# Prompt FoX with the values stationary in column halves, probabilities normalised before their transposes, and the sample-state loads issued by GpSimd

## The chip, the cores and the metric

The kernel runs on one core of one Trainium2 chip. The metric is the device time of one execution, in microseconds (us). A core has five engines with queues of their own: TensorE (PE, with its weight loads shown as PEld), VectorE (DVE), ScalarE (ACT), GpSimd (POOL) and SyncE (SP). Each runs its instructions in the order in which they stand in the program, and waits at semaphores for the others. Sixteen DMA engines move the transfers that SP, ACT and POOL issue.

## The reference, cut to what matters

One layer of a hybrid decoder, for a prompt of 512 tokens and for 8 sequences with 4 new tokens each. Two branches read one input projection. Branch A is a gated DeltaNet (GDN) behind a short causal convolution. Branch B is forgetting attention (FoX): softmax attention with a decay term. After both come gates, an output projection, a layer norm, and a mixture of 64 experts, which takes the larger part of the time. The change touches FoX for the prompt and the order of some transfers in the GDN stage.

```python
def one_block(args):                       # FoX, 128 queries of 8 heads
    qc, fc, pc = args
    s = jnp.einsum('bqhd,bkhd->bhqk', qc, k) * scale + jnp.transpose(fc, (0, 2, 1))[..., None] - fk
    s = jnp.where(pc[:, None] >= pos[None, :], s, -jnp.inf)
    p = jax.nn.softmax(s, axis=-1)
    return jnp.einsum('bhqk,bkhd->bqhd', p, v)
...
def step(s, xs):                           # GDN, 64 tokens of a chunk
    w1c, w2c, qgc, aqkc, kdc, glc = xs
    u = w1c - jnp.einsum('bhck,bhkv->bhcv', w2c, s)
    o = jnp.einsum('bhck,bhkv->bhcv', qgc, s) + jnp.einsum('bhij,bhjv->bhiv', aqkc, u)
    s = glc[..., None, None] * s + jnp.einsum('bhck,bhcv->bhkv', kdc, u)
    return s, o
```

In the GDN a triangular system has to be solved for each chunk first. The 32 sample rows run through the same recurrence token by token.

## The kernel before, in words

The program is a row of blocks, and all engines meet at the end of each. Three of them matter here.

**Prompt FoX** (lines 773 to 931). A job j is a pair (t, h): 128 queries t, head h, and keys up to block t, so that the work grows from one key block (t = 0, jobs 0 to 7) to four (t = 3, jobs 24 to 31). A job goes round the engines: PE makes the scores (`scores`, L784 to L787, two heads at a time, three jobs ahead), DVE adds the causal mask and takes the maxima (`maxima`, L875 and L876), ACT takes the exponentials with their row sum (`exponentials`, L906), PE transposes the probabilities (`prob_transposes`, L801), ACT copies them to SBUF (L922), and PE multiplies them with the values (L826): the transposed probabilities (128 x 128) are the stationary operand, 64 columns of values move, and the product stands with one query to a partition. Once the eight heads of a t are there, DVE normalises them (`normalise`, L866 and L868), PE transposes the four blocks (`out_transposes`, L793), and ACT copies them (`take_oT`, L898).

Between these steps lies the work of the GDN branch. In each iteration PE does half of an input projection (L668, eight matmuls of 272 columns), so that every four jobs, a group m = j // 4, give one more block of 128 channels. ACT copies it (`conv_in`, L711 to L716), DVE runs the four taps of the convolution over the block of the group before (`conv_part`, one tap in each job: L751 to L754, then L756 and L757), ACT takes a tanh (`conv_tanh`, L729 and L730), DVE finishes the gate (`conv_gate`, L736 and L737), PE transposes (`conv_rows`, L693), and DVE copies the rows (`take_rows`, L763).

**GDN** (lines 1371 to 1781). For each t of four, DVE forms a triangular matrix (L1519, L1520). Its blocks of 16 x 16 go to memory and back in another layout through SP's queue (`store_key_blocks`, L1689; `load_key_blocks`, L1694). DVE inverts the blocks there (`block_inverses`, L1530 to L1532), and the inverses go back the same way (`move_block_inverses`, L1699 and L1703) to `levels` on PE (L1415). Then come the states (L1466 to L1474 on PE, L1552 to L1555 on DVE). PE fills its waits with pieces of later projections (L1205, L1210), whose weights SP loads in slabs of 2 MB (`load_later`, L227; `send_later(j)` waits until the slab before in that buffer has been used). SP issues in the order of its program: slab 3, six loads of the sample state (L1681 to L1683), key blocks of t = 0, slab 4, and so on. POOL runs the recurrence of the sample rows on its own from L1746 to L1770, and then stores its state and outputs (L1774 to L1778) and loads the weights of branch B (L1781).

The functions around the change:

Of the kernel before, what the change touches and what calls it, by code (L numbers as in the profile page):

```python
# [12 lines left out]
P = 128  # L13
# [94 lines left out]
def build(nc, A, O):  # L108
# [489 lines left out]
    probT = [at(T1 + 10496 + 512 * i, PT, P) for i in range(2)]  # L598
    o_rows = at(T2 + 1400, W)
# [3 lines left out]
    o_norm, oT_mm, oT_sb = Tick(nc, "o_normalised"), Tick(nc, "oT_in_psum"), Tick(nc, "oT_copied")  # L603
# [170 lines left out]
    with nc.Block() as block:  # L774
        @block.tensor
        def _(pe):
# [12 lines left out]
            def out_transposes(t):  # L789
                pe.wait_ge(o_norm.sem, t + 1)  # L790
                out = open_bank(pe, ("oT", t), RING)
                for cc in range(CW):
                    mm = nc.tensor.transpose(out[:, cc * P:(cc + 1) * P], o_rows[:, cc * P:(cc + 1) * P], ident)  # L793
                close_bank(("oT", t), mm)

            def prob_transposes(j):
                pe.wait_ge(s_exp.sem, j + 1)
# [15 lines left out]
            for j, (t, h) in enumerate(JOBS):  # L813
# [6 lines left out]
                if j % 4 == 2 and m >= 2:  # L820
                    conv_rows(pe, m - 2, RING)
                pe.wait_ge(pT_sb.sem, j + 1)
                if t and h == 0:
                    pe.wait_ge(o_norm.sem, t)
                for s in range(t + 1):
                    mm = nc.tensor.matmul(bank[4][:, h * HD:(h + 1) * HD], probT[j % 2][:, s, :],  # L826
                                          v_tm[:, s, h * HD:(h + 1) * HD], start=s == 0, stop=s == t)
                pv_mm.inc(mm)
                if t and h == 3:
                    out_transposes(t - 1)  # L830
            keep_warm(bank[0][:, 0:P], 4)
            out_transposes(PT - 1)
            keep_warm(bank[0][:, 0:P], 6)
# [24 lines left out]
        def _(dve):  # L858
            step = chained(dve, vch)

            def normalise(t):
                dve.wait_ge(pv_mm.sem, H * (t + 1))
                if t:
                    filled(dve, ("oT", t - 1))
                cols = slice(H * t, H * t + H)
                step(nc.vector.reciprocal(rinv[:, cols], rsum[:, cols]))  # L866
                src = bank[4].ap().rearrange("p (h d) -> p h d", h=H)
                o_norm.inc(nc.vector.tensor_tensor(o_rows.rearrange("p (h d) -> p h d", h=H), src,  # L868
                                                   rinv[:, cols].unsqueeze(2).to_broadcast([P, H, HD]), ALU.mult))
# [9 lines left out]
            for j, (t, h) in enumerate(JOBS):  # L879
                if t == 0 or h != 1:  # L880
                    maxima(j)
# [2104 lines left out]
```

## Time and profile before

| | |
|---|---|
| median of 3 runs | 1532.11 us (1530.42 to 1545.51) |
| the profiled execution | 1546.38 us, of which the span of the trace is 1544.6 us |
| busy share of the span | PE 90%, DVE 36%, ACT 19%, POOL 20% |
| mean granted TensorE clock | 0.948 of full speed |
| moved by DMA | 358.53 MB, mean 232 GB/s |
| GDN, t = 3, on the span's clock | SP issues the last block inverses from 609.29 to 612.92; POOL issues the state stores from 579.35, the weights of branch B at 600.17 us |
| end of GDN | the next block's first transfer is issued at 644.03 us |

The profile cuts the span into 40 slices of 38.6 us:

```profile
PE   5999999999959997889978799999899999999966
DVE  2001465452723464445876334311111111111138
POOL 5000000000259992000044101211111111111000
PEclk8899999999989998989978899999999999999988
DMA  9411310222463435374001879999999999999575
```

A digit is the busy share of a slice in tenths, and PEclk is the granted clock. Prompt FoX lies in slices 4 to 7, the GDN stage in slices 11 to 16, and the experts from slice 22 on. In the rows of a timeline the columns are start, duration, engine, line, operation, the tensors, the shape and the count; a bracket at the end says how long the engine had been idle and what ended that. A row of busy time per stretch has the stretch and its length, the busy us and instructions of PE, PEld, DVE, ACT and POOL, and then the granted clock, the DMA share and GB/s. A row of a group of instructions ends with busy us, mean ns of one, and the idle time before them.

### The profile page before, as it was taken

The numbers are of one execution on the slowest core, as the hardware profiler recorded it, in microseconds if no ns is written. First come the engines' busy times: TensorE is split into PE (matmuls) and PEld (weight loads), VectorE is DVE, ScalarE is ACT, GpSimd is POOL, SyncE is SP. The second block draws the span as 40 slices with busy tenths as digits, with TensorE's granted clock in tenths as the row PEclk, the third lists the DMA queues.
The fourth block names the chain that finished last, engine by engine and source line by source line (L and its number), as shares of the span: only waits on it lengthen the run. The fifth ranks groups of instructions, "written<-read, shape, count | busy, mean of one in ns | idle before, by whom it ended". The sixth has DMA issues, their size and how long they took to land. (4 is left out here: it accounts for less than half of the span.)

```text
span 1544.6 us, 22271 instructions
## 1 busy us (share of the span) xinstructions
PE 1391.6 (90%) x8654; PEld 796.7 (52%) x8654; DVE 563.7 (36%) x1296; ACT 294.3 (19%) x678; POOL 306.7 (20%) x328
## 2 busy tenths in 40 slices
PE   5999999999959997889978799999899999999966
PEld 3876777664647775776444334443344333433322
DVE  2001465452723464445876334311111111111138
ACT  1002333443313221211112001111111111111121
POOL 5000000000259992000044101211111111111000
PEclk8899999999989998989978899999999999999988
DMA  9411310222463435374001879999999999999575
GB/s 340 160 55 39 108 57 0 74 78 96 148 169 132 138 134 165 133 286 176 34 28 31 338 315 391 410 406 420 422 406 399 408 420 377 416 411 421 208 302 235
DMA packets 114980, 358.53 MB, mean 232 GB/s; under 512 B 37203, under 2 KB 39379, under 8 KB 88755
## 3 DMA queue, kind: packets, MB, share of 16 engines
q1 hardware_dynamic: 89910, 303.43, 51.0%
q0 software_dynamic: 15520, 39.17, 6.5%
q10 hardware_dynamic: 9446, 14.51, 2.7%
q8 instruction: 70, 1.15, 0.3%
q14 instruction: 34, 0.28, 0.0%
HBM read 331.49 MB, written 38.15 MB: 239 GB/s over the span
## 5 line engine op out<-in xcount | busy, mean ns | idle before, releaser
L2127 PE MATMUL bank<-arena 128*32 128x512 f32 (+2 forms) x1536 | 335.5, 616 | 22.5 <-DMA arena<-in_w_up 22.5
L2127 PEld LDWEIGHTS bank<-arena 128*32 128x32 f32 (+2 forms) x1536 | 119.1, 138 | 206.4 <-issue 205.2
L2135 PE MATMUL bank<-arena 128*32 128x512 f32 (+2 forms) x768 | 168.6, 598 | 0.7 <-DVE arena L2882 0.7
L2114 POOL DMA_INDIRECT expert_rows<-arena x46 | 46.5, 1010 | 486.5 <-PE bank L2120 419.7
L2876 DVE TENSOR_TENSOR arena<-arena,bank 128x256 f32<-128x256 f32 x46 | 19.4, 421 | 323.9 <-ACT arena L2530 323.9
L1210 PE MATMUL bank<-arena 128*128 128x272 f32 x512 | 130.1, 407 | 2.9 <-DMA arena<-in_w_in 2.2
L438 PE MATMUL bank<-arena 128*128 128x272 f32 x480 | 114.5, 401 | 4.5 <-DVE arena L1996 2.1
L1210 PEld LDWEIGHTS bank<-arena 128*128 128x128 f32 x512 | 96.7, 195 | 29.8 <-issue 5.9
L2135 PEld LDWEIGHTS bank<-arena 128*32 128x32 f32 (+2 forms) x768 | 55.0, 134 | 110.3 <-issue 109.4
L438 PEld LDWEIGHTS bank<-arena 128*128 128x128 f32 x480 | 93.0, 194 | 25.4 <-DVE arena L1996 3.0
L668 PE MATMUL bank<-arena 128*128 128x272 f32 x384 | 100.5, 406 | 0.0
L455 PE MATMUL bank<-arena 128*128 128x512 f32 (+3 forms) x304 | 89.6, 455 | 0.5 <-DVE arena L2664 0.5
L2530 ACT ACTIVATE arena<-bank 128x256 f32<-128x256 f32 x46 | 17.6, 383 | 347.4 <-PE bank L2127 347.4
L2888 DVE COPY arena<-bank 128x512 f32<-128x512 f32 x46 | 31.8, 691 | 126.9 <-PE bank L2135 126.9
L668 PEld LDWEIGHTS bank<-arena 128*128 128x128 f32 x384 | 70.4, 193 | 14.0 <-issue 1.7
L455 PEld LDWEIGHTS bank<-arena 128*128 128x128 f32 (+1 forms) x304 | 48.5, 200 | 40.3 <-issue 38.9
L2592 POOL DMA_INDIRECT expert_lists<-arena x34 | 32.7, 963 | 150.8 <-DVE arena L2718 141.6
L2536 ACT COPY arena<-bank 128x512 f32<-128x512 f32 x46 | 27.0, 587 | 152.5 <-PE bank L2135 152.5
L2120 PE MATMUL bank<-arena 128*128 128x128 f32 x368 | 49.5, 279 | 7.2 <-DMA arena<-h_rows,arena 7.2
L2110 POOL DMA_INDIRECT arena<-h_rows,arena x46 | 47.1, 1023 | 38.8 <-DVE arena L2054 19.6
L1735 POOL MEMSET arena<- 64x128 f32 x2 | 0.4, 199 | 254.3 <-POOLq L1252 254.3
L2120 PEld LDWEIGHTS bank<-arena 128*128 128x128 f32 x368 | 43.3, 145 | 8.4 <-issue 8.4
(482 smaller groups left out, 1804.2 us busy)
## 6 DMA issues: line engine op xcount, KB each, us to landing
arena<-in_w_gate SPq DMA_DIRECT2D x64, 1024.0 KB
arena<-in_w_up SPq DMA_DIRECT2D x64, 1024.0 KB
arena<-in_w_down SPq DMA_DIRECT2D x64, 1024.0 KB, 15.4
arena<-in_w_ada SPq DMA_DIRECT2D x12, 2048.0 KB, 9.2
arena<-in_w_in SPq DMA_DIRECT2D x11, 2048.0 KB, 9.0
arena<-expert_rows SPq DMA_DIRECT2D x8, 2048.0 KB, 25.5
gate_logits<-arena ACTq DMA_DIRECT2D x16, 272.0 KB, 3.6
arena<-gate_logits SPq DMA_DIRECT2D x8, 544.0 KB, 5.4
```

Source lines behind the costliest of these rows:

```text
L438: mm = nc.tensor.matmul(pair[i][:, 0:HALF], w[:, k, m * P:(m + 1) * P], rhs[:, k, i * HALF:(i + 1) * HALF], start=k == 0, stop=k == kt - 1)
L455: mm = nc.tensor.matmul(out, lhs[:, k, t * P:t * P + n], w[:, k, cols], start=k == 0, stop=k == kt - 1)
L668: mm = nc.tensor.matmul(out[:, 0:HALF], w[:, k, (m % 4) * P:(m % 4 + 1) * P], hT[:, k, half * HALF:(half + 1) * HALF], start=k == 0, stop= ...
L1210: mm = nc.tensor.matmul(out[:, 0:HALF], w[:, k, m * P:(m + 1) * P], hT[:, k, half * HALF:(half + 1) * HALF], start=k == 0, stop=k == KD - 1)
L2110: return nc.gpsimd.indirect_dma_start(out=into, out_offset=None, in_=h2_d, in_offset=bass.IndirectOffsetOnAxis(ap=rows, axis=0), bounds_ch ...
L2114: return nc.gpsimd.indirect_dma_start(out=y_d, out_offset=bass.IndirectOffsetOnAxis(ap=rows, axis=0), in_=of, in_offset=None, bounds_check ...
L2120: mm = nc.tensor.transpose(bank[half][:, k * P:(k + 1) * P], of[:, kk * P:(kk + 1) * P], ident)
L2127: mm = nc.tensor.matmul(out[rows].rearrange("p (a n) -> p a n", a=2), x[:, k, rows], gate_up_slot(n)[:, :, k, :], start=k == 0, stop=k == ...
L2135: mm = nc.tensor.matmul(out[rows, :], h[:, k, rows], down_slot(n)[:, k, 512 * half:512 * half + 512], start=k == 0, stop=k == 1)
L2536: nc.scalar.copy(Yb[u % RY][:, 0:512], bank[5][:, :]).then_inc(y_a.sem, 1)
L2592: scat.inc(nc.gpsimd.indirect_dma_start(out=list_rows, out_offset=bass.IndirectOffsetOnAxis(ap=adi[:, t, k:k + 1], axis=0), in_=tokval[:, ...
L2888: nc.vector.tensor_copy(Yb[u % RY][:, 512:D], bank[6][:, :]).then_inc(y_v.sem, 1)
```

## The change

In prompt FoX the operands of the last product change places. The values of a head (128 x 64) are stationary and 128 columns of transposed probabilities move, so the product comes out transposed. Two heads are done together in odd iterations, one in the lower and one in the upper 64 partitions of the output, that is, in the two column halves of the array. The output transposes go, and ACT copies the product as it stands. Because the queries now lie along the free axis, DVE normalises the probabilities themselves, per job and before PE transposes them: a reciprocal of one column, and a scaling of 128 x 128(t + 1). In every fourth job this stands right behind the maxima, and otherwise behind the tap of the convolution. `take_rows` moves from the end of a group to the first job of the next. `probT` has three buffers.

In the GDN stage POOL issues the six loads of the sample state, ahead of its multiplications of z, where SP issued them behind slab 3. SP issues slab 11 behind the last key blocks and not ahead of them. POOL stores the sample outputs first, and the new state only after the last block inverses have come back.

```diff
@@ -595,12 +595,11 @@
 
 
     prob = [at(T1 + 9472 + 512 * i, PT, P) for i in range(2)]
-    probT = [at(T1 + 10496 + 512 * i, PT, P) for i in range(2)]
-    o_rows = at(T2 + 1400, W)
+    probT = [at(a, PT, P) for a in (T1 + 10496, T1 + 11008, T2 + 1400)]
     KV = [at(a, 2 * NPG, W) for a in (T2 + 2000, T2 + 4048, X0 + 13696)]
     s_mm, s_max, s_exp = Tick(nc, "scores_product"), Tick(nc, "scores_max"), Tick(nc, "probs_done")
     pT_mm, pT_sb, pv_mm = Tick(nc, "probsT_in_psum"), Tick(nc, "probsT_copied"), Tick(nc, "values_product")
-    o_norm, oT_mm, oT_sb = Tick(nc, "o_normalised"), Tick(nc, "oT_in_psum"), Tick(nc, "oT_copied")
+    p_norm, oT_sb = Tick(nc, "probs_normalised"), Tick(nc, "oT_copied")
     NKV = len(KV)
     kv_load = [Tick(nc, f"pages_loaded{i}") for i in range(NKV)]
     JOBS = [(t, h) for t in range(PT) for h in range(H)]
@@ -786,15 +785,8 @@
                 s_mm.inc(nc.tensor.matmul(even, E8_all[low, h, :], nF_all[low, 0:n], start=False, stop=True))
                 s_mm.inc(nc.tensor.matmul(odd, q[high], k[high], start=False, stop=True))
 
-            def out_transposes(t):
-                pe.wait_ge(o_norm.sem, t + 1)
-                out = open_bank(pe, ("oT", t), RING)
-                for cc in range(CW):
-                    mm = nc.tensor.transpose(out[:, cc * P:(cc + 1) * P], o_rows[:, cc * P:(cc + 1) * P], ident)
-                close_bank(("oT", t), mm)
-
             def prob_transposes(j):
-                pe.wait_ge(s_exp.sem, j + 1)
+                pe.wait_ge(p_norm.sem, j + 1)
                 if j >= 2:
                     pe.wait_ge(pT_sb.sem, j - 1)
                 for s in range(JOBS[j][0] + 1):
@@ -819,18 +811,19 @@
                     scores(j + 3)
                 if j % 4 == 2 and m >= 2:
                     conv_rows(pe, m - 2, RING)
+                if j % 2 == 0:
+                    continue
                 pe.wait_ge(pT_sb.sem, j + 1)
-                if t and h == 0:
-                    pe.wait_ge(o_norm.sem, t)
+                if t and h == 1:
+                    pe.wait_ge(oT_sb.sem, t)
+                pair = slice(P * (h // 2), P * (h // 2) + P)
                 for s in range(t + 1):
-                    mm = nc.tensor.matmul(bank[4][:, h * HD:(h + 1) * HD], probT[j % 2][:, s, :],
-                                          v_tm[:, s, h * HD:(h + 1) * HD], start=s == 0, stop=s == t)
+                    for i in (j - 1, j):
+                        head, half = JOBS[i][1], slice(HD * (i % 2), HD * (i % 2) + HD)
+                        mm = nc.tensor.matmul(bank[4][half, pair], v_tm[:, s, head * HD:(head + 1) * HD], probT[i % 3][:, s, :],
+                                              start=s == 0, stop=s == t)
                 pv_mm.inc(mm)
-                if t and h == 3:
-                    out_transposes(t - 1)
             keep_warm(bank[0][:, 0:P], 4)
-            out_transposes(PT - 1)
-            keep_warm(bank[0][:, 0:P], 6)
 
         @block.sync
         def _(sp):
@@ -858,15 +851,11 @@
         def _(dve):
             step = chained(dve, vch)
 
-            def normalise(t):
-                dve.wait_ge(pv_mm.sem, H * (t + 1))
-                if t:
-                    filled(dve, ("oT", t - 1))
-                cols = slice(H * t, H * t + H)
-                step(nc.vector.reciprocal(rinv[:, cols], rsum[:, cols]))
-                src = bank[4].ap().rearrange("p (h d) -> p h d", h=H)
-                o_norm.inc(nc.vector.tensor_tensor(o_rows.rearrange("p (h d) -> p h d", h=H), src,
-                                                   rinv[:, cols].unsqueeze(2).to_broadcast([P, H, HD]), ALU.mult))
+            def normalise(j):
+                probs = prob[j % 2][:, 0:JOBS[j][0] + 1, :]
+                dve.wait_ge(s_exp.sem, j + 1)
+                step(nc.vector.reciprocal(rinv[:, j:j + 1], rsum[:, j:j + 1]))
+                p_norm.inc(nc.vector.tensor_scalar(probs, probs, rinv[:, j:j + 1], None, ALU.mult))
 
             def maxima(j):
                 t = JOBS[j][0]
@@ -877,25 +866,25 @@
 
             CONV_AT = {5: (0,), 6: (1, 2), 7: (3,)}
             for j, (t, h) in enumerate(JOBS):
-                if t == 0 or h != 1:
-                    maxima(j)
-                if t and h == 0:
-                    maxima(j + 1)
-                    normalise(t - 1)
+                maxima(j)
+                if j % 4 == 0:
+                    normalise(j)
                 m = j // 4
                 for i in CONV_AT.get(j, ()) if j < 8 else (j % 4,):
                     conv_part(dve, m - 1, i)
+                if j % 4:
+                    normalise(j)
                 if m >= 2 and j % 4 == 1:
                     conv_gate(dve, m - 2)
-                if m >= 2 and j % 4 == 3:
-                    take_rows(dve, m - 2)
-            normalise(PT - 1)
+                if m >= 3 and j % 4 == 0:
+                    take_rows(dve, m - 3)
+            take_rows(dve, len(JOBS) // 4 - 3)
 
         @block.scalar
         def _(act):
             def take_oT(t):
-                src = filled(act, ("oT", t))
-                read(("oT", t), nc.scalar.copy(oTb[:, :, t * P:(t + 1) * P], src.ap().rearrange("p (c n) -> p c n", c=CW)))
+                act.wait_ge(pv_mm.sem, CW * (t + 1))
+                oT_sb.inc(nc.scalar.copy(oTb[:, :, t * P:(t + 1) * P], bank[4].ap().rearrange("p (c n) -> p c n", c=CW)))
 
             def exponentials(j):
                 act.wait_ge(s_max.sem, j + 1)
@@ -917,15 +906,15 @@
                     exponentials(j + 1)
                 n = P * (t + 1)
                 act.wait_ge(pT_mm.sem, j + 1)
-                if j >= 2:
-                    act.wait_ge(pv_mm.sem, j - 1)
-                pT_sb.inc(nc.scalar.copy(probT[j % 2][:, 0:t + 1, :].rearrange("p s n -> p (s n)"), bank[2 + j % 2][:, 0:n]))
+                if j >= 3:
+                    act.wait_ge(pv_mm.sem, (j - 3) // 2 + 1)
+                pT_sb.inc(nc.scalar.copy(probT[j % 3][:, 0:t + 1, :].rearrange("p s n -> p (s n)"), bank[2 + j % 2][:, 0:n]))
                 m = j // 4
                 if j % 2:
                     conv_in(act, m, j % 4 // 2)
                 if j % 4 == 0 and m >= 2:
                     conv_tanh(act, m - 2)
-                if t and h == 4:
+                if t and h == 0:
                     take_oT(t - 1)
             take_oT(PT - 1)
             conv_silu(act, HALVED)
@@ -1674,14 +1663,6 @@
                 load_later(sp, j)
 
             send_later(3)
-            st = A["state_ssm"][0].rearrange("b h k v -> (b h) k v")
-            sp.wait_ge(rows_out.sem, rows_out.n)
-            for half in range(2):
-                r = slice(64 * half, 64 * half + 64)
-                in_load.inc(sp.dma_start(sS[r], st[:, :, 32 * half:32 * half + 32]), 16)
-                in_load.inc(sp.dma_start(sx[r], scr.rearrange("b h t i d -> (b h) t i d")), 16)
-                in_load.inc(sp.dma_start(sab[r], scr_ab.rearrange("b h t c -> (b h) t c")), 16)
-
             def store_key_blocks(t):
                 sp.wait_ge(lt_done.sem, t + 1)
                 for a in range(NB):
@@ -1718,9 +1699,9 @@
             send_later(9)
             move_block_inverses(2)
             send_later(10)
-            send_later(11)
             store_key_blocks(3)
             load_key_blocks(3)
+            send_later(11)
             move_block_inverses(3)
             sp.wait_ge(st_sb2.sem, 2 * PT)
             sv4 = A["ssm_prompt"][0, 0].rearrange("(c two) k v -> two k c v", two=2)
@@ -1736,6 +1717,14 @@
                 i16_made.inc(pool.affine_select(out=half, in_=half, compare_op=ALU.not_equal, fill=1.0, base=8 * g,
                                                 pattern=[[1, 8], [-1, 16]], channel_multiplier=0))
             pool.wait_ge(i16_made.sem, 2)
+
+            st = A["state_ssm"][0].rearrange("b h k v -> (b h) k v")
+            pool.wait_ge(rows_out.sem, rows_out.n)
+            for half in range(2):
+                r = slice(64 * half, 64 * half + 64)
+                in_load.inc(pool.dma_start(sS[r], st[:, :, 32 * half:32 * half + 32]), 16)
+                in_load.inc(pool.dma_start(sx[r], scr.rearrange("b h t i d -> (b h) t i d")), 16)
+                in_load.inc(pool.dma_start(sab[r], scr_ab.rearrange("b h t c -> (b h) t c")), 16)
 
             for t in range(NT):
                 z = z_tm[:, t, :].rearrange("p (h d) -> p h d", h=H)
@@ -1769,14 +1758,16 @@
                 sum_keys(so[:, t, :])
             step(nc.gpsimd.tensor_copy(skv, so[:, 0, :]))
             out = A["ssm_sample"][0].rearrange("b h k v -> (b h) k v")
-            for half in range(2):
-                r = slice(64 * half, 64 * half + 64)
-                state_out.inc(pool.dma_start(out[:, :, 32 * half:32 * half + 32], sS[r]), 16)
-                so_back.inc(pool.dma_start(scr_o.rearrange("b h t d -> (b h) t d")[:, :, 32 * half:32 * half + 32], so[r]), 16)
+            halves_of = [(slice(64 * i, 64 * i + 64), slice(32 * i, 32 * i + 32)) for i in range(2)]
+            for r, cols in halves_of:
+                so_back.inc(pool.dma_start(scr_o.rearrange("b h t d -> (b h) t d")[:, :, cols], so[r]), 16)
             pool.wait_ge(so_back.sem, 32)
             for b in range(DB):
                 so_back.inc(pool.dma_start(qkv_tm[DS * b:DS * b + DS, PT, 0:W].rearrange("p (h d) -> p h d", h=H),
                                            scr_o[b].rearrange("h t d -> t h d")), 16)
+            pool.wait_ge(um_in.sem, 16 * NB * PT)
+            for r, cols in halves_of:
+                state_out.inc(pool.dma_start(out[:, :, cols], sS[r]), 16)
             pool.wait_ge(state_out.sem, 32)
             branch_in[1].inc(pool.dma_start(wbb, A["w_branch_b"][0].rearrange("(k p) n -> p k n", p=P)), 16)
 
```

## Rows read from the trace of the kernel before

**Rows 1.** Busy time per stretch, prompt FoX, jobs 8 to 31.

```profile
177.20:272.80 95.60, 91.92 (x527) 69.57 (x526) 53.91 (x128) 35.51 (x109) 0.00 (x0) 1.00 0.09 29
```

**Rows 2.** Timeline, prompt FoX, group of jobs 12 to 15.

```profile
191.39 0.44 PE L801 MATMUL bank<-arena 128*128 128x128 f32 x2
...
192.42 0.17 DVE L751 COPY arena<-arena 128x3 f32<-128x3 f32 x1 [1.69 <-ACT arena L716]
...
193.31 0.61 PE L793 MATMUL bank<-arena 128*128 128x128 f32 x4
...
193.76 2.00 PE L668 MATMUL bank<-arena 128*128 128x272 f32 x8
...
195.81 0.56 PE L826 MATMUL bank<-arena 128*128 128x64 f32 x4
196.02 0.69 DVE L736 SCALAR_TENSOR_TENSOR arena<-arena 128x512 f32<-128x512 f32 x1 [0.67 <-ACT arena L730]
196.21 2.05 PE L668 MATMUL bank<-arena 128*128 128x272 f32 x8
...
197.64 0.74 DVE L756 SCALAR_TENSOR_TENSOR arena<-arena 128x512 f32<-128x512 f32 x1
...
198.38 0.44 PE L801 MATMUL bank<-arena 128*128 128x128 f32 x2
```

**Rows 3.** Groups of instructions, DVE, prompt FoX.

```profile
L756 DVE SCALAR_TENSOR_TENSOR arena<-arena 128x512 f32<-128x512 f32 x21 | 15.6, 744 | 0.1
...
L757 DVE SCALAR_TENSOR_TENSOR arena<-arena 128x32 f32<-128x32 f32 x21 | 5.3, 252 | 0.7
...
L763 DVE COPY arena<-bank 128x512 f32<-128x512 f32 x6 | 4.2, 692 | 20.6 <-PE bank L693 20.6
```

**Rows 4.** Groups of instructions, sample FoX: DVE normalising 288 columns.

```profile
L1105 DVE TENSOR_SCALAR arena<-arena 128x288 f32<-128x288 f32 x8 | 3.0, 371 | 0.3
...
L1104 DVE RECIPROCAL arena<-arena 128x1 f32<-128x1 f32 x8 | 1.3, 163 | 5.3 <-ACT arena L1078 5.3
```

**Rows 5.** Timeline, sample FoX: eight matmuls in four column groups.

```profile
282.34 0.64 PE L1005 MATMUL bank<-arena 128*32 128x256 f32 x8
```

**Rows 6.** Timeline, end of prompt FoX and start of sample FoX.

```profile
272.84 1.00 PE L826 MATMUL bank<-arena 128*128 128x64 f32 x8
...
275.61 0.58 ACT L898 COPY arena<-bank 128x512 f32<-128x512 f32 x1 [1.75 <-PE bank L793]
...
278.56 1.06 PE L988 MATMUL bank<-arena 128*128 128x128 f32 x8 [1.65 <-PEq L774]
```

**Rows 7.** Timeline of SP's queue, GDN, t = 0.

```profile
422.34 0.40 SPq L227 DMA_DIRECT2D arena<-in_w_in  x1
...
438.28 3.90 SPq L1689 DMA_DIRECT2D key_blocks<-arena  x8
444.57 1.09 SPq L1694 DMA_DIRECT2D arena<-key_blocks  x2
```

**Rows 8.** Timeline of DVE, GDN, t = 0.

```profile
447.35 0.28 DVE L1530 TENSOR_TENSOR arena<-bank,arena 128x120 f32<-128x120 f32 x1 [19.87 <-DMA arena<-key_blocks]
```

**Rows 9.** Timeline of PE, GDN, t = 0.

```profile
454.07 3.64 PE L1205 MATMUL bank<-arena 128*32 128x512 f32 x16 [13.14 <-DMA arena<-in_w_ada]
...
468.72 1.15 PE L1415 MATMUL bank<-arena 64*64 64x64 f32 x32
```

**Rows 10.** Timeline of SP's queue, GDN, key blocks of t = 3.

```profile
580.94 10.03 SPq L1689 DMA_DIRECT2D key_blocks<-arena  x8
595.56 1.11 SPq L1694 DMA_DIRECT2D arena<-key_blocks  x2
```

**Rows 11.** Timeline of DVE and PE behind these key blocks.

```profile
598.57 0.28 DVE L1530 TENSOR_TENSOR arena<-bank,arena 128x120 f32<-128x120 f32 x1 [5.49 <-DMA arena<-key_blocks]
...
607.73 0.37 PE L1472 MATMUL bank<-arena 64*64 64x64 f32 x1 [8.52 <-DVE arena L1552]
```

**Rows 12.** Busy time per stretch, PE after that wait.

```profile
607.70:617.80 10.10, 10.07 (x64) 8.20 (x64) 3.76 (x7) 0.00 (x0) 0.00 (x0) 0.56 0.11 15
```

## The prediction

> **What bounds the kernel now.** I read the page's slices first, then the busy time per stretch, then the waits and the timelines of the two stages that the change touches. The experts take more than half of the time and nothing of theirs changes; what is won or lost ahead of them moves them as a whole, since all engines meet between blocks.
>
> In prompt FoX, jobs 8 to 31 last 95.6 us and PE is busy in 91.9 of them at full clock [rows 1]: PE is the bound, with 3.7 us of waits. The reader should see how near the next bound lies. In the group of jobs 12 to 15 DVE starts the first tap (192.42) as soon as ACT has copied the projection, and the transpose of job 14 at 198.38 comes straight from that chain: tap, maxima of 13, tap, gate (which waited 0.67 for the tanh), maxima of 14, exponential of 14 [rows 2]. So DVE's order matters as much as PE's work.
>
> In the GDN stage two waits stand out. At t = 0 DVE idles 19.87 us for the key blocks [rows 8]: it had made them at about 427.4 (447.35 less the idle time), but SP stored them only at 438.28, because the six sample-state loads stood between slab 3 (422.34) and the stores [rows 7]. Slab 4 is issued behind those blocks too, PE waits 13.14 us for it, and only then comes to the inverses at 468.72 [rows 9]. At t = 3 the stores go out right behind slab 11 and take 14.6 us to the reload (580.94 to 595.56) where t = 0 took 6.3 [rows 7, 10]. DVE waits 5.49 us, PE 8.52 [rows 11], and PE then works 10.1 us at a mean clock of 0.56, near the lower of its two levels [rows 12].
>
> **Part 1, PE in FoX.** The value product of job 12 (two key blocks) takes 0.40 us from its start to the next (195.81 to 196.21), 0.20 a block [rows 2]. Jobs 8 to 31 have 8 x (2 + 3 + 4) = 72 blocks, 14.4 us. Afterwards a block has 128 moving columns. If the two column halves run at once, a pair of heads costs what one did, and 7.2 us go; if they run one after another, nothing goes. The nearest row has eight matmuls of 256 columns in four column groups in 0.64 us [rows 5], where eight of 272 in the whole array take 2.05 [rows 2]: groups overlap. I take 7.2. The output transposes cost 0.45 a time (193.31 to 193.76) [rows 2], three times in this stretch: 1.35. Without waits PE would then need 95.6 - 3.7 - 7.2 - 1.35 = 83.4 us.
>
> Against this part speaks a rule of the Trainium skill, TensorEngine Tiling (Array Packing), Key Properties: changing the tiling mode drains the engine. No row prices a drain by itself; the eight column-group matmuls show no large one. By that rule each of the 16 pairs pays a little more, and the first rival below has its size.
>
> **Part 2, DVE in FoX.** Added per job: a reciprocal (0.16, with its wait 0.20) and a scaling, which I put between 0.3 and 0.5 by the 0.371 for 288 columns [rows 4]: 0.35 for 256. That is 0.55, and DVE is only 56% busy (53.9 of 95.6) [rows 1], so by sums it is hidden. By order it is not. In job 13 normalising stands behind the tap, in job 14 too, and `take_rows` now stands between the first tap and the maxima of 13; PE cannot transpose before `normalise`. From 192.42 to the transpose of 14 took 5.96 us [rows 2]. Added: row copy 0.73 (0.69 and its own wait), two normalisings 1.10, and one tap of 0.74 + 0.25 and gaps = 1.07 [rows 3], since job 14's tap now lies ahead of its transpose. Taken off: the exponential of 14, which the tap now hides (0.74, 197.64 to 198.38), and 0.43 of the wait for the tanh. The chain is 5.96 + 0.73 + 1.10 + 1.07 - 0.74 - 0.43 = 7.7, and job 14 is ready at 200.1. PE without waits: 191.39 to 198.38 was 6.99, less 0.45 (output transposes), 0.40 (job 12 has no product of its own any more) and about 0.28 of waiting: ready at 197.25. So PE waits 2.85 us in this group, in two pieces. The same sum gives 2.1 for the first group (no rows to take yet), 2.6 for each of the two at t = 2 and 2.3 for each at t = 3, where longer scores give PE more to do meanwhile. Together 14.75 us: 83.4 + 14.75 = 98.2, **2.6 us more than now**. The waits that the old `take_rows` and `normalise(t - 1)` gave are gone in this, and the later tap is what is late in their place. Jobs 0 to 7: 0.8 less product, about 0.7 more wait at job 6, where two taps stand ahead of normalising: zero.
>
> At the end of the stage ACT's copy came 2.77 us after the start of the last product (272.84 to 275.61) [rows 6], through normalising and transposes. Now about 0.95 for the pair and 0.2 for the semaphore: 1.6 less. PE's idle time there grows from 1.65 us [rows 6] to about 2.4; if its clock falls, that costs up to the 4.4 us that the stretch at 0.56 lost (10.1 x 0.44) [rows 12]. I take nothing, as 2.4 is nearer to 1.65 than to 8.52 [rows 6, 11]. FoX: +2.6 - 1.6 = **+1.0**, ends -14 and +6.
>
> **Part 3, sample-state loads on POOL.** SP is free at 427.4. POOL issues the same six loads from about 424, when the sample rows are stored, then does its z products, which were finished before and now run while DVE waits. POOL's own recurrence starts at about 438 to 440 as before, ends near 579, and nothing needs its output before the stage ends past 620. The stores go out 11 us earlier, but into busy DMA engines. Best case: as quick as at 438.28, reload at 427.4 + 6.3 = 433.7. Behind a slab under contention the reload came 14.6 us after the slab [rows 10]; slab 3 went at 422.34 to 422.74, so 437.4 [rows 7]. Worst case, the loads hold the stores up as long as now: 444.57. I take 437.4, the row with the same company: 7.2 us earlier. Inverses on PE followed the reload by 24.15 us through slab 4 (444.57 to 468.72) [rows 7, 9], and that path moves whole. **-7.2**, ends -11 and 0.
>
> A rule of the Trainium skill speaks against it (DMA: Bandwidth & Descriptors, Issuing engines are not separate DMA queues): loads from SP, ACT and POOL share the same DMA engines, and another issuer saves only issue time. The slow stores at t = 3 agree. This is the second rival.
>
> **Part 4, slab 11 and the state stores.** With neither ahead of the last key blocks, the stores take 6.3 again, the reload lands before DVE is ready (598.57 - 5.49 = 593.1), and PE's wait ends 5.5 us earlier. Slab 11 goes out at 580.94 + 6.3 + 1.2 = 588.4, lands at about 596.8 (slab 4 took 8.4, from 444.57 + 1.1 to 454.07) and PE's product with it ended at 599.2 before (607.73 - 8.52) [rows 7, 9 to 11]: in time. PE then idles 3 us, not 8.5; how much of the 4.4 us at low clock comes back is open, so 5.5 to 9.9, and I take 7.0. The price is late work on POOL's queue: behind the wait for the last inverses (issued until 612.9 by the table above, so in at about 614; now some 601) stand state stores of 1 MB and the 2 MB of branch weights, which PE wants at the start of the next block (644 in the table, now 629 or 630). The stores take 6.3 if they go like the key blocks of t = 0 and 14.6 if like those of t = 3, the weights 8.4 like slab 4 [rows 7, 9, 10]: they land between 616 and 624, hidden with 5 us or more to spare. **-7.0**.
>
> **Sum**: +1.0 - 7.2 - 7.0 = -13.2 against the profiled execution's own 1546.4 (span 1544.6 and 1.8 around it), or 0.85%. That execution was 14.3 us above the median of the runs shown, so I put 0.85% on the median: 1532.1 - 13.1 = 1519.
>
> **Rivals.** Half-hidden column halves: they run one after another or drain, and the second pair of each group (2 + 3 + 4 blocks, twice) costs 0.20 a block more, 3.6, plus small change; the first pair hides in PE's waits. Total -9: 1523. For it the rule above, against it the overlapping groups [rows 5]. 0.10.
>
> PE stays the bound in FoX, because I read DVE's chain too long: 83.4 in place of 98.2, total -28: 1504. For it DVE's 56%, against it the row at 198.38, which already hangs on that chain [rows 1, 2]. 0.15.
>
> Engines, not issue, hold the key blocks: part 3 gives 3, the clock stays low in part 4 (5.5): total -7.5, 1524.5. 0.22.
>
> Slower: POOL's two halves of loads are themselves drawn out, each as long as the stores behind slab 11 (14.6) [rows 10]. From 424 they last to 453, and the key blocks with them. Every us past 444.57 costs one; from 450.8 on the whole is slower than before, and 453 gives +2.2: 1534. 0.05.
>
> **How the numbers follow.** My forecast has 0.48. The range 1505 to 1529 takes in the forecast's own ends and most of the rivals. 1% is 15.3 us, about what a measurement of this kernel can tell from no change. Faster by more: the PE-bound rival and two fifths of the forecast and a little of the others, 0.40. Slower by more has only the fourth rival's far end, 0.05. Within: 0.55.
>
> **What would show it.** Right: PE's waits in FoX move to the transposes of the second and third job of each group, released by DVE's scaling, some 14 us in all, and the stage is no shorter; DVE's wait at 447 shrinks to about 12 us and the one at 598 goes; PE's 13 us wait for slab 4 halves. Wrong: FoX shorter by 10 us with PE busy throughout; key blocks still reloaded at 444; a new wait of PE for the branch weights.

## The result: half of the forecast gain

| | median | runs | ratio to before, 95% interval |
|---|---|---|---|
| before, beside the first runs of after | 1538.61 us (1528.49 to 1545.51) | 20 | |
| after | 1532.49 us (1519.29 to 1537.31) | 20 | 0.995 [0.993, 0.997] |
| after, a second set of runs | 1531.26 us (1518.96 to 1534.80) | 10 | 0.9942 [0.9913, 0.9972] |
| before, beside that set | 1537.51 us (1524.82 to 1549.73) | 26 | |

The change makes the kernel about 0.5% faster. The forecast was 1519, 0.85% faster, within 1505 to 1529, so the time lies above the range. The profiled execution of after took 1530.74 us, of which its span is 1529.0.

Three stretches of after, with the columns of [rows 1]: the 97.5 us from the transposes of job 8 to the last values product, which answer to [rows 1]; the GDN stage; and all that follows it.

```profile
176.00:273.50 97.50, 85.49 (x511) 59.64 (x509) 64.83 (x170) 36.73 (x109) 0.00 (x0) 1.00 0.09 28
...
387.30:626.49 239.19, 218.02 (x2610) 167.26 (x2610) 121.54 (x277) 61.53 (x174) 154.86 (x112) 0.97 0.47 146
626.49:1529.00 902.51, 811.36 (x3792) 375.37 (x3792) 312.84 (x691) 123.37 (x235) 129.64 (x143) 0.94 0.79 315
```

The same two later stretches of the profiled execution of before:

```profile
388.30:644.03 255.73, 222.80 (x2610) 171.51 (x2610) 119.98 (x277) 61.44 (x174) 150.12 (x106) 0.94 0.44 137
644.03:1544.60 900.57, 811.82 (x3792) 375.31 (x3792) 312.81 (x691) 123.25 (x235) 129.99 (x143) 0.94 0.79 316
```

FoX is not shorter: 97.5 us for 95.6, although PE has 6.4 us less to do in it. GDN is 16.5 us shorter in this pair of executions. What follows differs by 1.9 us with the same code.

**FoX after the change.** Timeline of jobs 12 to 15, in the columns of [rows 2]:

```profile
195.40 0.35 DVE L858 TENSOR_SCALAR arena<-arena 128x256 f32<-128x256 f32 x1
...
195.80 0.44 PE L793 MATMUL bank<-arena 128*128 128x128 f32 x2 [1.35 <-DVE arena L858]
...
198.65 0.35 DVE L858 TENSOR_SCALAR arena<-arena 128x256 f32<-128x256 f32 x1
...
199.06 0.44 PE L793 MATMUL bank<-arena 128*128 128x128 f32 x2 [0.98 <-DVE arena L858]
```

and DVE's new scaling, in the columns of [rows 3]:

```profile
L858 DVE TENSOR_SCALAR arena<-arena 128x256 f32<-128x256 f32 x8 | 2.8, 353 | 0.3
```

The scaling of 256 columns takes 0.353 us where 0.35 was taken from [rows 4]. Both waits are at the transposes of a group's second and third job, and DVE's new scaling ends both. PE's waits in those 97.5 us (total us, times, longest) have only this line:

```profile
PE bank L793 <- DVE arena L858: 12.0, 12, 1.5
```

The end of the stage answers to [rows 5, 6]:

```profile
267.70 1.10 PE L823 MATMUL bank<-arena 128*64 128x128 f32 x16
268.73 2.10 PE L667 MATMUL bank<-arena 128*128 128x272 f32 x8
...
273.47 1.09 PE L823 MATMUL bank<-arena 128*64 128x128 f32 x16
...
277.56 1.06 PE L977 MATMUL bank<-arena 128*128 128x128 f32 x8 [1.91 <-PEq L773]
```

Two heads by four key blocks are sixteen instructions and take 1.03 us to the next one (267.70 to 268.73). Before, one head by four blocks took 0.84 to 0.94. Four instructions of 128 columns on the whole array took 0.45 us [rows 2], so sixteen one after another would need about 1.8 us. So the two halves do run at once. The next stage begins 4.09 us behind the start of the last product, before it was 5.72 [rows 6].

**GDN after the change.** SP's and POOL's queues at t = 0 and t = 3, which answer to [rows 7, 10]:

```profile
426.10 3.79 SPq L1670 DMA_DIRECT2D key_blocks<-arena  x8
438.75 1.17 SPq L1675 DMA_DIRECT2D arena<-key_blocks  x2
...
571.28 3.62 SPq L1670 DMA_DIRECT2D key_blocks<-arena  x8
576.09 1.11 SPq L1675 DMA_DIRECT2D arena<-key_blocks  x2
```

```profile
423.97 1.86 POOL L1725 DMA_DIRECT2D arena<-in_state_ssm  x1 [9.85 <-DMA sample_rows<-arena]
425.82 0.59 POOL L1726 DMA_DIRECT2D arena<-sample_rows  x1
...
429.04 0.54 POOL L1727 DMA_DIRECT2D arena<-sample_gates  x1
...
611.88 0.81 POOL L1772 DMA_DIRECT2D arena<-in_w_branch_b  x1 [8.93 <-DMA out_ssm_sample<-arena]
```

At t = 0 the stores go out as soon as DVE has made the blocks, 12.2 us earlier on the span's clock, but the reload follows 12.65 us later where it took 6.3. At t = 3 it follows after 4.8 us, where it took 14.6. DVE and PE at these places, as in [rows 8, 9, 11]:

```profile
441.71 0.28 DVE L1519 TENSOR_TENSOR arena<-bank,arena 128x120 f32<-128x120 f32 x1 [15.43 <-DMA arena<-key_blocks]
...
583.54 0.28 DVE L1519 TENSOR_TENSOR arena<-bank,arena 128x120 f32<-128x120 f32 x1
```

```profile
448.24 3.52 PE L1194 MATMUL bank<-arena 128*32 128x512 f32 x16 [10.30 <-DMA arena<-in_w_ada]
...
592.71 0.27 PE L1461 MATMUL bank<-arena 64*64 64x64 f32 x1 [2.85 <-DVE arena L1541]
```

DVE's wait of 19.87 us became 15.43, not 12. PE's 13.14 became 10.30, not half. At t = 3 DVE no longer waits for its blocks and PE waits 2.85 us for 8.52. The 10.1 us behind that wait have a mean clock of 0.83 in place of 0.56 [rows 12]; other profiles differ here, as is told under part 4 below:

```profile
592.70:602.80 10.10, 9.82 (x128) 8.04 (x128) 3.74 (x7) 1.42 (x4) 3.11 (x2) 0.83 0.22 45
```

### The profile page after: what moved, and what is told of

It reads as the page before. It is cut to its first block and busy times, and to the rows that moved or that the text cites. A ratio compares the mean times of both kernels' runs of the same rounds, so it can differ in the third digit from the quotient of the medians.

```text
span 1529.0 us, 22268 instructions
## 1 busy us (share of the span) xinstructions
PE 1375.8 (90%) x8626; PEld 777.7 (51%) x8626; DVE 578.4 (38%) x1352; ACT 295.7 (19%) x678; POOL 311.1 (20%) x334
## 5 line engine op out<-in xcount | busy, mean ns | idle before, releaser
L1199 PE MATMUL bank<-arena 128*128 128x272 f32 x512 | 128.2, 403 | 1.1 <-DMA arena<-in_w_in 0.4
L438 PE MATMUL bank<-arena 128*128 128x272 f32 x480 | 111.2, 393 | 6.2 <-DVE arena L1987 3.8
L1199 PEld LDWEIGHTS bank<-arena 128*128 128x128 f32 x512 | 95.4, 192 | 27.3 <-issue 6.6
L438 PEld LDWEIGHTS bank<-arena 128*128 128x128 f32 x480 | 90.9, 190 | 25.9 <-DVE arena L1987 4.7
L667 PE MATMUL bank<-arena 128*128 128x272 f32 x384 | 100.8, 407 | 0.0
L667 PEld LDWEIGHTS bank<-arena 128*128 128x128 f32 x384 | 70.6, 194 | 17.2 <-issue 4.5
L2111 PEld LDWEIGHTS bank<-arena 128*128 128x128 f32 x368 | 43.3, 145 | 8.4 <-issue 8.4
```

Of the source, the lines that this page charges most:

```text
L438: mm = nc.tensor.matmul(pair[i][:, 0:HALF], w[:, k, m * P:(m + 1) * P], rhs[:, k, i * HALF:(i + 1) * HALF], start=k == 0, stop=k == kt - 1)
L667: mm = nc.tensor.matmul(out[:, 0:HALF], w[:, k, (m % 4) * P:(m % 4 + 1) * P], hT[:, k, half * HALF:(half + 1) * HALF], start=k == 0, stop= ...
L1199: mm = nc.tensor.matmul(out[:, 0:HALF], w[:, k, m * P:(m + 1) * P], hT[:, k, half * HALF:(half + 1) * HALF], start=k == 0, stop=k == KD - 1)
L2111: mm = nc.tensor.transpose(bank[half][:, k * P:(k + 1) * P], of[:, kk * P:(kk + 1) * P], ident)
```

## The experiments

All ratios are to the kernel before, run beside them (median 1537.5 us in both rounds). The stages of every profile, in us on its span's clock: FoX lasts from PE's first scores to its first matmul in the next stage; GDN begins with PE's first product of it (as at 388.3 before); "issued" and "back" are SP's rows for the store and the reload of key blocks, and the stage ends with the next block's first transfer.

| profile | FoX lasts | GDN begins | t = 0 issued, back | t = 3 issued, back | ends | GDN lasts | after it |
|---|---|---|---|---|---|---|---|
| before | 129.7 | 388.3 | 438.28, 444.57 | 580.94, 595.56 | 644.03 | 255.7 | 900.6 |
| before_again | 128.1 | 388.2 | 437.37, 442.95 | 576.91, 587.98 | 638.36 | 250.2 | 900.8 |
| fox_only | 130.3 | 387.9 | 439.46, 444.56 | 578.72, 587.86 | 640.05 | 252.2 | 895.5 |
| pool_only | 128.5 | 382.6 | 423.07, 435.61 | 572.21, 583.40 | 632.36 | 249.8 | 894.0 |
| late_only | 128.2 | 384.7 | 433.95, 439.44 | 573.42, 578.58 | 631.09 | 246.4 | 895.3 |
| gdn_only | 129.6 | 388.2 | 427.18, 439.77 | 573.64, 578.44 | 631.02 | 242.8 | 896.3 |
| after | 130.3 | 387.3 | 426.10, 438.75 | 571.28, 576.09 | 626.49 | 239.2 | 902.5 |
| after_again | 128.9 | 387.2 | 428.29, 441.15 | 573.65, 578.46 | 628.85 | 241.7 | 902.5 |
| fox_order | 114.3 | 369.6 | 408.48, 421.97 | 555.80, 560.61 | 612.37 | 242.8 | 901.5 |
| late_loads | 114.3 | 375.9 | 416.72, 423.66 | 557.58, 562.39 | 616.48 | 240.6 | 902.9 |

### after_again: the changed kernel once more

No edit.

> The changed kernel once more, with a second profile. Theory A (both profiles are typical): the parts ahead of the experts are some 17 us shorter than before and the ratio is near 0.990. Theory B (the profiled execution of before was a slow one of its kind ahead of the experts): its GDN stage is as in the first profile of the changed kernel, 349 us from 277.6 to 626.5, and the ratio is near 0.995. Theory C (time gained ahead is given back): the experts' part from the end of GDN to the end takes 5 to 8 us more than the 900.6 us of before.

Measured: 1531.26 us, ratio 0.9942 [0.9913, 0.9972]. The stage lengths repeat within 2.5 us. The small gain is real: both sets of runs show it, with intervals clear of 1.

### gdn_only and fox_only: the two halves of the change

gdn_only is before with these edits alone, fox_only is after without them:

```diff
-                in_load.inc(sp.dma_start(sS[r], st[:, :, 32 * half:32 * half + 32]), 16)
+                in_load.inc(pool.dma_start(sS[r], st[:, :, 32 * half:32 * half + 32]), 16)
...
-            send_later(11)
             store_key_blocks(3)
             load_key_blocks(3)
+            send_later(11)
...
-                state_out.inc(pool.dma_start(out[:, :, 32 * half:32 * half + 32], sS[r]), 16)
+            pool.wait_ge(um_in.sem, 16 * NB * PT)
+            for r, cols in halves_of:
+                state_out.inc(pool.dma_start(out[:, :, cols], sS[r]), 16)
```

> The kernel before with the changes of the GDN stage alone (sample-state loads on POOL, slab 11 and state stores later). Theory A: 14 to 17 us less than before, ratio 0.989 to 0.991. Theory B: 6 to 8 us less, ratio near 0.995. If FoX were the part that gains, no change.

> The kernel before with the changes of prompt FoX alone. My account (PE saves some 12 us of work and waits, DVE's order gives them back): 0 to 2 us more than before, ratio 1.000 to 1.001, PE's waits for the scaling of the probabilities 12 to 15 us in all. If the column halves were what pays: 8 us less.

Measured: gdn_only 1528.85 us, ratio 0.9948 [0.992, 0.9975]; fox_only 1539.26 us, ratio 1.0002 [0.997, 1.0035]. The gain comes from the transfers alone. The FoX half gives nothing that these runs can tell from zero, and its stage lasts 130.3 us, as in after.

### fox_order: the same work of DVE in another order

From job 8 on, in each group of four jobs, the maxima of the second job go ahead of the first tap and those of the third ahead of the gate. The second and third job are normalised ahead of their tap, and the rows are taken behind the third tap:

```diff
...
             CONV_AT = {5: (0,), 6: (1, 2), 7: (3,)}
             for j, (t, h) in enumerate(JOBS):
-                maxima(j)
+                m = j // 4
+                if m < 2:
+                    maxima(j)
+                    normalise(j)
+                    taps(j, m)
+                    continue
                 if j % 4 == 0:
+                    maxima(j)
                     normalise(j)
-                m = j // 4
-                for i in CONV_AT.get(j, ()) if j < 8 else (j % 4,):
-                    conv_part(dve, m - 1, i)
-                if j % 4:
+                    maxima(j + 1)
+                    taps(j, m)
+                elif j % 4 == 1:
                     normalise(j)
-                if m >= 2 and j % 4 == 1:
+                    taps(j, m)
+                    maxima(j + 1)
                     conv_gate(dve, m - 2)
-                if m >= 3 and j % 4 == 0:
-                    take_rows(dve, m - 3)
+                elif j % 4 == 2:
+                    normalise(j)
+                    taps(j, m)
+                    if m >= 3:
+                        take_rows(dve, m - 3)
+                else:
+                    maxima(j)
+                    taps(j, m)
+                    normalise(j)
...
```

`taps(j, m)` is the loop over `conv_part` of after.

> The changed kernel with DVE's order in prompt FoX altered from job 8 on: maxima of a group's second job ahead of the first tap, normalising ahead of the tap in the second and third job, rows taken behind the third tap. The same instructions. If DVE's order is what holds PE, its 12.7 us of waits for the scaling fall below 4 and the kernel is 8 to 11 us faster than the changed one, ratio to before 0.987 to 0.990. If DVE's amount of work holds PE, the waits stay at 10 us or more and nothing is gained.

Measured: 1516.45 us (1509.34 to 1522.75), ratio 0.9854 [0.9822, 0.9885]: faster than both kernels, and by more than the 8 to 11 us expected (1516.45 for 1531.26 of after). Its stretch from job 8 to the last product, and PE's only wait for the scaling, which ends where the stretch begins:

```profile
172.70:255.80 83.10, 83.10 (x510) 60.54 (x510) 63.92 (x170) 36.52 (x108) 0.00 (x0) 1.00 0.11 34
```

```profile
PE bank L793 <- DVE arena L858: 0.6, 1, 0.6
```

DVE is busy for 63.92 us, in after for 64.83, and PE no longer waits for it within the stretch, where it waited 12.0 us. The loop shrinks from 97.5 to 83.1 us. No instruction was saved by this; what cost the time was the order on an engine that is idle for a third of the time in after.

### pool_only and late_only: the two GDN parts by themselves

pool_only is before with the first edit of gdn_only's diff, the loads on POOL. late_only is before with its other two, slab 11 and the state stores moved.

> The kernel before with one edit: the six sample-state loads are issued by POOL in place of SP; slab 11 and the state stores stay where they were. Theory: part 3 is worth about 4 us, not the 7.2 predicted, because the stores of the first key blocks go out 11 us earlier but their reload then comes 12.6 us behind them in place of 6.3. Expected then: reload at t = 0 some 52 us behind the start of the GDN stage (56.3 before), GDN stage near 249 (255.7 before), stores to reload at t = 3 still 9 to 15 us, median 4 us lower: ratio 0.997. Rival (the order of issue was the whole of it): GDN near 243, ratio 0.994, and part 4 is worth nothing by itself.

> The kernel before with the other edit of the GDN stage alone: slab 11 behind the last key blocks, the state stores behind the last block inverses; the sample-state loads stay on SP. Theory: part 4 is worth 5 us or more by itself. Expected: reload at t = 0 still some 56 us behind the start of the stage, stores to reload at t = 3 near 5 us in place of 9 to 15, DVE's wait for the key blocks of t = 3 gone, GDN stage 246 to 250, ratio 0.996. Rival (the last wait only shrinks because the first one moved): DVE's wait at t = 3 stays at 3 us or more and the ratio is 0.999 to 1.001.

Measured: pool_only 1532.78 us, ratio 0.997 [0.9953, 0.9987]; late_only 1530.23 us, ratio 0.9956 [0.9932, 0.9979]. SP's queue in pool_only, where the reload at t = 0 comes 12.5 us behind the stores, and 11.2 us at t = 3:

```profile
423.07 3.71 SPq L1681 DMA_DIRECT2D key_blocks<-arena  x8
435.61 1.17 SPq L1686 DMA_DIRECT2D arena<-key_blocks  x2
...
572.21 4.41 SPq L1681 DMA_DIRECT2D key_blocks<-arena  x8
583.40 1.78 SPq L1686 DMA_DIRECT2D arena<-key_blocks  x2
```

and in late_only, where it comes 5.5 and 5.2 us behind them:

```profile
433.95 3.98 SPq L1689 DMA_DIRECT2D key_blocks<-arena  x8
439.44 1.09 SPq L1694 DMA_DIRECT2D arena<-key_blocks  x2
...
573.42 3.63 SPq L1689 DMA_DIRECT2D key_blocks<-arena  x8
578.58 1.67 SPq L1694 DMA_DIRECT2D arena<-key_blocks  x2
```

In these rows each part acts where it was put and not at the other place. The rival to part 4, that its wait shrinks only because the first one moved, falls. Slab 11 and the state stores moved together in late_only; what each of the two gives, no run separates.

### late_loads: who holds the first key blocks

fox_order with the loads kept out of the way of those blocks:

```diff
+            for t in range(NT):
+                z = z_tm[:, t, :].rearrange("p (h d) -> p h d", h=H)
+                step(nc.gpsimd.tensor_tensor(z, z, normg.unsqueeze(1).to_broadcast([P, H, HD]), ALU.mult))
...
             pool.wait_ge(rows_out.sem, rows_out.n)
+            pool.wait_ge(n16_in.sem, 32)
...
```

The second wait ends once the key blocks of t = 0 are back, and the same loop over t is taken away behind the loads.

> The version with the changed DVE order in FoX (1516.45 us), with one more edit: POOL multiplies its z rows first and issues the six sample-state loads only when the key blocks of t = 0 are back. Two theories of what holds the first key blocks 12.6 us between store and reload in the kernel after. POOL's 1.4 MB of loads in short runs share the DMA engines with them: then stores to reload falls to 6 us or less, the reload comes some 46 us behind the start of the GDN stage in place of 52, and GDN gets 4 to 6 us shorter, ratio near 0.982. Slab 3, issued just ahead of the stores on SP's own queue, holds them: stores to reload stays at 12 us, GDN 242 to 243, ratio 0.985 as without the edit. In both the recurrence on POOL starts some 15 us later and must still end ahead of the stage; if it doesn't, the kernel is slower than without the edit.

Measured: 1515.81 us (1500.59 to 1521.12), ratio 0.9835 [0.9798, 0.9873]. SP's queue, with slab 3 just ahead of the stores as in after:

```profile
411.73 0.40 SPq L227 DMA_DIRECT2D arena<-in_w_in  x1
416.72 3.65 SPq L1687 DMA_DIRECT2D key_blocks<-arena  x8
423.66 1.17 SPq L1692 DMA_DIRECT2D arena<-key_blocks  x2
```

The reload comes 6.9 us behind the stores, in fox_order 13.5: POOL's loads held the blocks, and slab 3 at most the little that is left over the 5 to 6.3 of the four profiles with the loads on SP. The DMA view shows the same (queue: packets, MB, share of the 16 engines; then issues, KB each, median us from issue to landing). After, 418 to 450 us:

```profile
q1 hardware_dynamic: 3794, 4.48, 43.4%
q0 software_dynamic: 448, 1.45, 21.4%
...
key_blocks<-arena SPq DMA_DIRECT2D x8, 8.0 KB, 8.1
```

Before, 418 to 450 us, with the loads on SP's queue ahead of the stores:

```profile
q1 hardware_dynamic: 11898, 4.83, 61.0%
...
key_blocks<-arena SPq DMA_DIRECT2D x8, 8.0 KB, 1.6
```

and late_loads, 410 to 442 us, where they come behind the reload: 3.2 us from issue to landing.

```profile
q1 hardware_dynamic: 3814, 4.52, 43.1%
q0 software_dynamic: 448, 1.45, 20.5%
...
key_blocks<-arena SPq DMA_DIRECT2D x8, 8.0 KB, 3.2
```

The end of GDN keeps little of it: the stage is 2.2 us shorter than fox_order's, where 4 to 6 were expected, while the reload comes 4.6 us earlier in it (47.8 for 52.4). The lead holds up to the stores of t = 3, which go out 181.7 us into the stage for 186.2, and is lost behind them. At t = 3 PE waits 4.45 us for DVE, 3.05 in fox_order, and the 10.1 us behind the wait have a clock of 0.58, there 0.67. Whether the kernel is faster than fox_order stays open: their intervals overlap over most of their width.

### before_again: a second profile of the kernel before

No edit.

> The kernel before itself, for a second profile. Theory A (the profiled execution was typical ahead of the experts): GDN stage 253 to 257 us, and the gain of about 12 us of GDN in the profiles stands against 9 in the medians for another reason. Theory B (that execution was long there by chance, its key blocks of t = 3 drawn out to 14.6 us from store to reload): GDN 250 to 252 with 9 us from store to reload, and the real gain of the two GDN parts together is 8 to 10 us.

Measured: 1538.43 us (8 runs), ratio 0.9997 [0.9965, 1.0029]. GDN lasts 250.2 us and the last key blocks take 11.1 us from store to reload: theory B, for the greater part. PE's wait behind them is still there, 7.89 us at 603.07.

The three profiles with GDN as before have 255.7, 250.2 and 252.2 us, 252.7 on average. The four with both parts and the loads not delayed (242.8, 239.2, 241.7, 242.8) have 241.6.

## Why the prediction was wrong, step by step

**FoX, +1.0: right.** Over the profiles the stage lasts 129.8 us with the changed FoX (130.3, 130.3, 128.9) and 128.8 without it (129.7, 128.1, 128.5, 128.2, 129.6), a difference of 1.0. The steps hold for the greater part. PE's work was put at 83.4 us without waits, and fox_order, where the waits are gone, needs 83.1. The waits were put at 14.75; 97.5 less 83.1 is 14.4. Only 12.0 of it are shown as waits for DVE, and the other 2.4 stand in the rows as busy time (85.49 for 83.10), so the split is less sure than the sum. The products of jobs 8 to 31 took 15.8 us by their starts before (four each of 0.40 and 0.49, four each of 0.62 and 0.72, six of 0.84 and two of 0.94) and 9.7 after (four pairs each of 0.59, 0.81 and 1.03), which saves 6.1 where I took 7.2. With 6.1 the sum for PE's work would have been 84.5, so that it came so near to 83.1 is in part luck. The loop was put at 98.2 and took 97.5, and the tail gave 1.63 for 1.6. The first rival falls: it had the halves cost as much as two whole heads in half of the pairs. By the Trainium skill (TensorEngine Tiling (Array Packing), Key Properties) a change of tiling mode drains the engine; the pairs go up by 0.22 a block (0.37, 0.59, 0.81, 1.03) over a fixed 0.15, and whether that 0.15 is such a drain no run here shows. The rival "PE stays the bound" would have been right with another order on DVE, and in after it was not.

**Part 4, -7.0: right.** late_only has 246.4 us of GDN for 252.7, 6.3 less, and 6.8 less by its ratio (0.0044 x 1537.5). DVE's wait went, PE's fell to 2.96 us in late_only and 2.85 in after, where 3 were expected, and the weights of branch B, issued at 611.88 in after, made nobody wait. The share of the clock, 1.5 of the 7.0 us, is not shown. In the 10.1 us behind PE's wait the four profiles with the old order have a clock of 0.56, 0.69, 0.60 and 0.71 (after waits of 6.8 to 8.5 us), and the six with the new order 0.66, 0.66, 0.67, 0.58, 0.83 and 0.83 (after waits of 2.9 to 4.5); only the two of after stand out.

**Part 3, -7.2: this term was mis-sized.** The stores went out when the text said, at once behind DVE. Then they met the loads that had been moved. I took the reload to come at 437.4, from slab 3's issue and the 14.6 us of t = 3; it came at 438.75 in an execution whose GDN began 1.0 us earlier, so 2.4 us later than forecast. Against the start of the stage the reload moved from 55.6 us (mean of before, before_again, fox_only, late_only) to 52.5 (pool_only, gdn_only, after, after_again, fox_order): 3.1 us, not 7.2. pool_only's stage is 2.9 us shorter, its ratio gives 4.6 [2.0, 7.2], an interval that by itself would still reach 7.2. That is the rival "engines, not issue, hold the key blocks", which put this part at 3 with a chance of 0.22. On part 4 it left the clock low and took 5.5 us, where 6.3 to 6.8 were measured; its total of 7.5 lies next to the 7.7 that the ratio gives. By the rule of the Trainium skill named there (DMA: Bandwidth & Descriptors, Issuing engines are not separate DMA queues) transfers of all issuers share the same DMA engines, and the trace agrees: the loads on POOL still take 21.4% of the engines' time in those 32 us, and both queues together have 64.8%, SP's alone before had 61.0% (all traffic in the window was 6.85 MB after and 5.75 MB before). The issue time, which by that rule is all that another issuer saves, was 14.1 us on SP and 5.6 us on POOL. That the loads held the blocks is shown by late_loads; that they did it by sharing the engines is the reading that fits these shares.

**The base: the other half of the miss.** I put 0.85% on 1532.1 us, the median of three runs, the slowest of which had 1545.5 (the profiled execution, with 1546.4, is not among the three). Twenty runs, those three among them, have a median of 1538.6, 6.5 us higher. Of the 13.5 us between forecast and result, 6.5 are the base, and 7.0 are the size of the gain: 13.1 forecast, 6.1 by the medians. With 1538.6 as the base the forecast would have been 1525.5, and the range, moved along with it, would have held the result. By the ratio the gain is 7.7 us [4.6, 10.8], and the stages of the profiles give 10.1 (11.1 in GDN less 1.0 in FoX), inside that interval. So the stages show 3.1 us less than the 13.2 of the sum, for the greater part in part 3; the other 4.0 us, between 10.1 and 6.1, no run places. Twenty runs a side tell 0.5% from no change, where the prediction put that limit at about 1%. The sum was also built on one execution of before, whose last key blocks took 14.6 us where three other profiles with slab 11 ahead show 9.1 to 11.2; such luck in one profile goes into the terms unseen.

What stays open: the stretch behind GDN lasts from 894.0 to 902.9 us in ten profiles, with the same code in it, and the two of after both lie at 902.5. The granted clock between 100 and 250 us into it differs (0.92, 0.73 and 0.83 in three stretches of 50 us in after, the same in after_again, and 0.96, 0.81 and 0.86 in gdn_only; the middle one is 0.77 to 0.81 in the eight profiles of the other kernels); whether the changed kernel meets the lower clock there more often than the others, two profiles cannot say.

## What to carry to other kernels

Where one engine is the bound and a second has a third of its time free, work put on the second can still cost its full length if it stands ahead of what the first waits for: write the second engine's order out from one release to the next, and try the order itself as an edit (it gave 14.4 us of a loop of 97.5 here, with no instruction saved). A queue that is freed of transfers helps only as far as those transfers don't go out at the same moment from elsewhere; keep them back until the short, urgent one is through. And a forecast of 1% needs a base of more than three runs, and waits read from more than one profile.

## What the runs showed of the hardware

The same six loads, 1.45 MB, cost SP 14.1 us of its queue before (from 424.10 to the end of the sixth at 438.23) and POOL 5.6 us in after (423.97 to 429.58). The long ones are the two loads of the sample rows, each right behind a load of half the state. SP's queue in before:

```profile
424.10 0.68 SPq L1681 DMA_DIRECT2D arena<-in_state_ssm  x1
424.83 9.01 SPq L1682 DMA_DIRECT2D arena<-sample_rows  x1
...
435.16 2.43 SPq L1682 DMA_DIRECT2D arena<-sample_rows  x1
```

POOL issues each of them in 0.54 to 0.59 us. With the loads on POOL they appear as 448 packets of its queue, and SP's has about 8,100 fewer (11898 to 3794). The runs don't show why SP's issue takes so long, nor whether the load of the sample rows or the load of the state ahead of it is the cause; that SP's queue stands still there for up to 9 us is what a schedule has to count.
